# Moving a 4.5 MB cache copy from tile 1's first loads to the prompt's bias table in a hybrid decoder layer

## The chip, the core and the metric

The kernel runs on one core of one Trainium2 chip. The core has five engines, each with an instruction stream of its own: TensorE (PE) for matrix products, VectorE (DVE), ScalarE (ACT), GpSimd (POOL) and SyncE (SP). SP computes nothing here; it issues transfers. POOL issues the indirect gathers. All transfers run on the core's 16 DMA engines. The metric is the device time of one execution in microseconds (us), lower being better; a median of several executions is given.

## The reference, cut to what matters

One decoder layer is applied to a prompt of 512 rows and to a sample batch of 8 sequences with 4 new rows each:

```
mod = silu(c) @ w_ada + b_ada          # 6 x 1024 columns: shift, scale, gate, twice
h   = rms_norm(x) * (1 + sc1) + sh1
z   = h @ w_in                         # queries, three pairs of keys/values, gates, GLU input
x   = x + gt1 * ([attention(z), conv(z)] @ w_out)
h2  = rms_norm(x) * (1 + sc2) + sh2
x   = x + gt2 * peer(h2)               # 8 heads x 16 experts per row, gathered by index
```

Two of the ten outputs hold old state shifted by the four new rows:

```
win      = concatenate([cache_win, new keys/values])   # 512 + 4 rows per sequence
new_win  = win[:, 4:]                                  # 508 old rows, 4 new ones
uh       = concatenate([state_conv, u])                # 30 + 4 rows per sequence
new_conv = uh[:, 4:]                                   # 26 old rows, 4 new ones
```

The old rows (8 x 508 x 256 and 8 x 26 x 512 floats) only move from an input in device memory to an output in device memory. No engine computes on them.

## The kernel before, in words

The rows are cut into five tiles: tiles 0 to 3 are 128 prompt rows each, tile 4 the 32 sample rows. A tile passes through the input projection (`in` units, matrix products at lines 647 and 675), attention and convolution, the output projection (`wo`, line 841), the expert queries (`pq`, line 857), and the routing by which DVE finds 128 expert numbers per row. Then POOL gathers expert rows: 128 gathers per prompt tile (line 1964), each bringing 128 rows of 2048 floats, 1 MB, into one of ten buffers `expert_rows`. For each gather DVE makes a dot product (line 1920), ACT a weight and a diagonal matrix (lines 1400, 1406, 1416), and PE two sets of products (line 1053), after which the buffer is free for the next gather. While one tile's experts are gathered and summed, the next tile's projections and attention run in between, in a fixed interleaving that is worked out when the program is built. Every engine executes its own list strictly in order.

Before all that, PE computes `mod` from 24 units of `w_ada` (line 616): units 0 to 7 at the start, units 8 to 19 between the heads of tile 0's attention, units 20 to 23 ahead of tile 1.

All weights come in units of 1 MB (128 partitions x 2048 floats) through three buffers `weight_units`. SP works through one list of units: `load_unit` waits until the buffer's last user has finished and issues the load; before each unit `aside(key)` issues whatever other transfers belong at that place. So the place of a transfer in SP's list is set by the key under which it stands in `aside`. Three keys matter here: `("ada", 8)`, the ninth `w_ada` unit, where the prompt's bias table (`bias_p`, 2 MB, called `prompt_bias` in the profile) is loaded for attention at line 1626; `("ada", 9)`, which stores tile 0's new keys and values; and `("in", 1, 5)`, tile 1's first `in` unit, where tile 1's rows are loaded (`load_x`). The only wait on the copy itself is the last one of SP's program (`s_store`).

Of the kernel before, what the change touches and what calls it, by code (L numbers as in the profile page):

```python
# [19 lines left out]
DT = 4  # L20
# [10 lines left out]
CK = 31  # L31
CMP_HID = 256
WIN = 512
# [1937 lines left out]
def sp_program(e, sp):  # L1971
    io, prod = e.io, e.prod
# [36 lines left out]
    def mod_rows(dst, sem, m, i):  # L2009

        sp.wait_ge(e.s_md[m], 16)
        c = slice(m * D, (m + 1) * D)
        if i < PT:
            sp.dma_start(dst[:], e.mod_dram[0:1, c].to_broadcast([P, D])).then_inc(sem, 16)
        else:
            for b in range(NB):
                sp.dma_start(dst[b * DT:(b + 1) * DT], e.mod_dram[1 + b:2 + b, c].to_broadcast([DT, D])).then_inc(sem, 16)

    def keep_mod(m):
        if m == 2:  # L2020
            sp.wait_ge(e.s_mr, 4)
        prod.freed(sp, ("adaR", 8 + 4 * m + 3))
        c = slice(m * D, (m + 1) * D)
        sp.dma_start(e.mod_dram[:, c], e.modr_g2[:] if m == 3 else e.modr[:, c]).then_inc(e.s_md[m], 16)

    def load_x(i):
        if i:
            sp.wait_ge(e.s_h2, i)
            sp.wait_ge(e.s_xo, 16 * i)
        src = io["x_prompt"][0, i * P:(i + 1) * P, :] if i < PT else io["x_sample"].rearrange("b t d -> (b t) d")  # L2030
        sp.dma_start(e.x[0:rows(i)], src).then_inc(e.s_xl, 16)

    def store_z(i):
        sp.wait_ge(e.s_zn, 2 * i + 2)

        def put(dst, src):
            sp.dma_start(dst, src).then_inc(e.s_zo, 16)

        r = rows(i)
        if i < PT:  # L2040
            at = slice(i * P, (i + 1) * P)
            of = [io[n].rearrange("o b s a g d -> (o b s) a (g d)")[at]
                  for n in ("new_cmp_prompt", "new_sel_prompt", "new_win_prompt")]
            v = [e.v[:, i, 0], e.v[:, i, 1]]
        else:
            of = [io[n].rearrange("o b s a g d -> (o b s) a (g d)") for n in ("new_cmp_sample", "new_sel_sample")]
            v = [e.vs[:, 0], e.vs[:, 1]]
        put(of[0].rearrange("s a n -> s (a n)"), e.zc[0:r, 0:2 * P])
        put(of[1][:, 0], e.zc[0:r, 2 * P:3 * P])
        put(of[1][:, 1], v[0])  # L2050
        if i < PT:
            put(of[2][:, 0], e.zw[0:r])
            put(of[2][:, 1], v[1])
        else:
            for b in range(NB):
                new = io["new_win_sample"][0, b, WIN - DT:].rearrange("w a g d -> w a (g d)")
                put(new[:, 0], e.zw[b * DT:(b + 1) * DT])
                put(new[:, 1], v[1][b * DT:(b + 1) * DT])

    def store_new_u(i):  # L2060
        prod.freed(sp, ("new_u", i))
        if i < PT:
            sp.dma_start(io["new_conv_prompt"][0, 0], e.urow[0:CK - 1]).then_inc(e.s_uo, 16)
        else:
            for b in range(NB):
                sp.dma_start(io["new_conv_sample"][0, b, CK - 1 - DT:, :], e.urow[b * DT:(b + 1) * DT]).then_inc(e.s_uo, 16)

    def store_x1(i):
        sp.wait_ge(e.s_x1, i + 1)
        sp.dma_start(e.x1_dram[i * P:i * P + rows(i)], e.x[0:rows(i)]).then_inc(e.s_xo, 16)  # L2070

    def load_y(i):

        if i:
            sp.wait_ge(e.s_yo, 16 * i)
        sp.wait_ge(e.s_xo, 16 * (i + 1))
        sp.dma_start(e.yt[0:rows(i)], e.x1_dram[i * P:i * P + rows(i)]).then_inc(e.s_yl, 16)

    def store_y(i):
        sp.wait_ge(e.s_y, i + 1)  # L2080
        dst = io["y_prompt"][0, i * P:(i + 1) * P, :] if i < PT else io["y_sample"].rearrange("b t d -> (b t) d")
        sp.dma_start(dst, e.yt[0:rows(i)]).then_inc(e.s_yo, 16)

    def load_w1(kv):
        sp.dma_start(e.w1_s, io["w1_units"][2 * kv:2 * kv + 2].rearrange("o p (k n) -> p o k n", k=8)).then_inc(e.s_w1, 16)

    def aside(key):

        kind, i = key[0], key[1]
        if key == ("ada", 4):  # L2090
            load_x(0)
        if key == ("ada", 8):
            sp.dma_start(e.bada, io["b_ada_rows"][:, 0:3 * D].to_broadcast([NB + 1, 3 * D])).then_inc(e.s_c1, 16)
            sp.dma_start(e.bada_g2, io["b_ada_rows"][:, 3 * D:].to_broadcast([NB + 1, D])).then_inc(e.s_c1, 16)
            sp.dma_start(e.norm2, io["norm2"].to_broadcast([NB + 1, D])).then_inc(e.s_c1, 16)
            sp.dma_start(e.bias_p[:], io["bias_prompt"]).then_inc(e.s_c2, 16)
            sp.dma_start(e.ptab[:], io["page_table"].rearrange("(o b) p -> o (b p)", o=1)).then_inc(e.s_pt, 16)
        if key == ("ada", 9):
            store_z(0)
        if key == ("ada", 18):  # L2100
            keep_mod(0)
        if key == ("wo", 0, 1):
            keep_mod(1)
        if key == ("wo", 0, 2):
            keep_mod(2)
        if key == ("in", 1, 8):
            keep_mod(3)
            mod_rows(e.g2, e.s_gl, 3, 0)
            load_y(0)
        if kind == "in" and key[2] == 3 and i >= PT - 1:  # L2110
            store_new_u(i)
        if kind == "in" and key[2] == 5 and i:
            load_x(i)
            if i == 1:
                sp.dma_start(io["new_win_sample"][0, :, 0:WIN - DT].rearrange("b w a g d -> b w (a g d)"),
                             io["cache_win_kv"][0, :, DT:].rearrange("b w a g d -> b w (a g d)")).then_inc(e.s_store, 16)
                sp.dma_start(io["new_conv_sample"][0, :, 0:CK - 1 - DT, :], io["state_conv"][0, :, DT:, :]
                             ).then_inc(e.s_store, 16)
            if i == PT:
                sp.wait_ge(e.s_rt, 2 * PT - 1)  # L2120
                sp.dma_start(e.cs, io["conv_history"]).then_inc(e.s_hist, 16)
                prod.wait(sp, ("o", PT - 1, H - 1))
                sp.wait_ge(e.s_zo, 16 * e.z_stores[PT - 1])
                sp.dma_start(e.bias_s, io["bias_sample"][:, 0:PAST + WIN]).then_inc(e.s_sb, 16)
        if key == ("wo", PT - 1, 3):
            prod.freed(sp, ("s2", PT - 1, H - 1))
            load_w1(0)
        if key == ("pages", 0, 0):
            sp.wait_ge(e.s_pt, 16)
        if key == ("pages", 1, 0):  # L2130
            prod.wait(sp, ("hs", 1, 1, 1))
            load_w1(1)
        if key == ("pages", 1, 2):
            store_z(PT)
            prod.freed(sp, ("z", PT, "w"))
            sp.dma_start(e.gate_dram, e.gates[0:NS]).then_inc(e.s_gs, 16)
            sp.dma_start(e.bias_new, io["bias_sample"][:, PAST + WIN:].rearrange("p (a n) -> p a n", a=2)
                         ).then_inc(e.s_sb, 16)
            sp.wait_ge(e.s_gs, 16)
            for b in range(NB):  # L2140
                src = bass.AP(e.gate_dram.tensor, b * DT * 3 * H, [[3, H], [3 * H, DT], [1, 3]])
                sp.dma_start(e.gates_s[b % 4 * 32:(b % 4 + 1) * 32, b // 4, :], src).then_inc(e.s_gs, 16)
        if kind == "wo" and key[2] == 0:
            if 0 < i < PT:
                store_z(i)
            if i:
                sp.wait_ge(e.s_h2, i)
            if i == PT:
                prod.wait(sp, ("cs", 3))
            mod_rows(e.mod_a, e.s_ga, 0, i)  # L2150
            if i:
                mod_rows(e.mod_b, e.s_gb, 2, i)
            if i >= 2:
                store_y(i - 2)
                load_y(i - 1)
        if key == ("pq", 0, 2):
            mod_rows(e.mod_b, e.s_gb, 2, 0)
        if kind == "pq" and key[2] == SLOTS - 1:
            store_x1(i)
            mod_rows(e.mod_a, e.s_ga, 1, i)  # L2160
# [4 lines left out]
    for j, key in enumerate(e.units):  # L2165
        aside(key)
        load_unit(j, key)
# [136 lines left out]
```

## Time and profile before

| | us |
|---|---|
| median of 3 runs | 2131.38 |
| the three runs | 2132.27, 2131.38, 2120.32 |
| the profiled execution: its own time | 2122.48 |
| the profiled execution: its span | 2120.8 |
| busy in the span: PE, DVE, ACT, POOL | 1529.5, 1239.4, 781.9, 698.6 |
| bytes moved by DMA | 782.09 MB, 369 GB/s in the mean |

The span runs from the first to the last recorded instruction; 1.7 us of the execution's own time lie around it. Times inside the trace are counted from the span's start. The trace separates the gathers' queue (q0, issued by POOL) from SP's queue (q1). A row of the timeline has the start, the duration, the engine (SPq is SP issuing), the line of the program, the operation, what is written from what, and in brackets how long the engine had been idle and what ended that.

### The profile page before, as it was taken

The numbers are of one execution on the slowest core, as the hardware profiler recorded it, in microseconds if no ns is written. First come the engines' busy times: TensorE is split into PE (matmuls) and PEld (weight loads), VectorE is DVE, ScalarE is ACT, GpSimd is POOL, SyncE is SP. The second block draws the span as 40 slices with busy tenths as digits, with TensorE's granted clock in tenths as the row PEclk, the third lists the DMA queues.
The fourth block names the chain that finished last, engine by engine and source line by source line (L and its number), as shares of the span: only waits on it lengthen the run. The fifth ranks groups of instructions, "written<-read, shape, count | busy, mean of one in ns | idle before, by whom it ended". The sixth has DMA issues, their size and how long they took to land.

```text
span 2120.8 us, 29350 instructions
## 1 busy us (share of the span) xinstructions
PE 1529.5 (72%) x9952; PEld 883.9 (42%) x9952; DVE 1239.4 (58%) x3327; ACT 781.9 (37%) x2225; POOL 698.6 (33%) x611
## 2 busy tenths in 40 slices
PE   6686468777768876868795675989687776769533
PEld 4556335334534444644252353545254332436100
DVE  0151685784686884686797359653555454443754
ACT  2231154662244754255483332252412232332322
POOL 0840122332323432323434232344323333323442
PEclk7877779778978877979797797979888878878765
DMA  7764999988999978999999989999989989999996
GB/s 280 272 251 160 370 375 420 399 315 331 421 415 397 413 326 355 377 386 422 424 386 420 425 365 371 399 419 393 424 319 377 406 327 342 367 413 384 414 413 275
DMA packets 149993, 782.09 MB, mean 369 GB/s; under 512 B 17392, under 2 KB 53136, under 8 KB 60932
## 3 DMA queue, kind: packets, MB, share of 16 engines
q0 software_dynamic: 78336, 570.46, 65.5%
q1 hardware_dynamic: 71509, 209.77, 25.9%
q8 instruction: 80, 1.31, 0.2%
q14 instruction: 68, 0.56, 0.1%
HBM read 773.75 MB, written 10.99 MB: 370 GB/s over the span
## 4 chain that ended last, share of the span: by engine, by line
PE 22%; DMA 13%; DVE 8%; issue 6%; SPq 3%; ACT 3%; POOL 1%; POOLq 0%; ACTq 0%; DVEq 0%
PE bank L1053 9%; DMA expert_rows<-in_expert_uv,expert_index 8%; PE bank L930 5%; DVE expert_rows L1920 3%; PE bank L857 2%; PE bank L841 1%; SPq L2007 1%; PE bank L675 1%; SPq L2002 1%; DMA weight_units<-in_win_values 1%; DMA weight_units<-in_win_keys 1%; DMA weight_units<-in_w_out_units 1%; DMA gate_or_shift_and_scale<-mod_dram 1%; PE bank L647 1%; PE bank L1056 1%
## 5 line engine op out<-in xcount | busy, mean ns | idle before, releaser
L1964 POOL DMA_INDIRECT expert_rows<-in_expert_uv,expert_index x544 | 626.5, 1152 | 1333.9 <-PE bank L1053 1090.0
L1920 DVE CUSTOM_DVE_ANT_0 expert_rows<-expert_rows,h_rows 128x1024 f32<-128x1024 f32 x544 | 658.6, 1223 | 383.2 <-DMA expert_rows<-in_expert_uv,expert_index 376.0
L1053 PE MATMUL bank<-expert_rows,weight_diagonals 64*64 64x512 f32 x4096 | 600.6, 713 | 120.4 <-ACT weight_diagonals L1416 95.2
L1400 ACT ACTIVATE group_gelu<-group_dots 128x2 f32<-128x2 f32 x272 | 55.2, 203 | 788.0 <-DVE group_dots L1920 748.0
L1053 PEld LDWEIGHTS bank<-expert_rows,weight_diagonals 64*64 64x64 f32 x4096 | 152.4, 153 | 396.4 <-issue 223.8
L857 PEld LDWEIGHTS bank<-stage_room,weight_units 128*128 128x128 f32 x1280 | 153.6, 200 | 40.4 <-issue 31.2
L1416 ACT ACTIVATE weight_diagonals<-consts_sb,group_weights 128x64 f32<-128x64 f32 (+1 forms) x544 | 158.1, 338 | 20.0 <-PE bank L1053 2.5
L857 PE MATMUL bank<-stage_room,weight_units 128*128 128x128 f32 (+1 forms) x1280 | 160.7, 286 | 5.7 <-DMA weight_units<-in_peer_q_units 3.1
L1406 ACT ACTIVATE group_weights<-group_gelu,expert_gate 128x1 f32<-128x1 f32 x544 | 130.5, 287 | 9.4
L930 PE MATMUL bank<-weight_units,prompt_bias 128*128 128x256 f32 x512 | 129.5, 404 | 0.0
L1532 DVE SCALAR_TENSOR_TENSOR conv_out<-stage_room,small_weights,conv_out 128x128 f32<-128x128 f32 (+1 forms) x480 | 125.4, 319 | 0.0
L930 PEld LDWEIGHTS bank<-weight_units,prompt_bias 128*128 128x128 f32 x512 | 97.8, 199 | 38.8 <-issue 26.5
L841 PE MATMUL bank<-weight_units,stage_room 128*128 128x256 f32 (+1 forms) x320 | 82.3, 419 | 29.8 <-DVE stage_room L1676 15.4
L1400 ACT ACT_TABLE_LOAD x80 | 102.6, 1283 | 1.4
L675 PE MATMUL bank<-weight_units,stage_room 128*128 128x256 f32 (+1 forms) x400 | 92.5, 386 | 3.1 <-DMA weight_units<-in_w_in_units 3.1
L647 PEld LDWEIGHTS bank<-stage_room,weight_units 128*128 128x128 f32 x640 | 75.3, 197 | 23.4 <-issue 15.9
L841 PEld LDWEIGHTS bank<-weight_units,stage_room 128*128 128x128 f32 (+1 forms) x320 | 60.6, 194 | 56.0 <-DVE stage_room L1676 17.9
L675 PEld LDWEIGHTS bank<-weight_units,stage_room 128*128 128x128 f32 (+1 forms) x400 | 68.6, 176 | 33.7 <-issue 15.2
L647 PE MATMUL bank<-stage_room,weight_units 128*128 128x128 f32 (+1 forms) x640 | 78.5, 283 | 4.3 <-ACT stage_room L1118 3.8
L1056 PE MATMUL bank<-expert_rows,weight_diagonals 128*32 128x512 f32 x128 | 29.1, 1059 | 54.7 <-ACT weight_diagonals L1416 43.3
L1225 ACT ACTIVATE stage_room<-stage_room,stats 128x128 f32<-128x128 f32 (+7 forms) x96 | 44.8, 468 | 50.5 <-DVE stats L1632 50.4
L780 PE MATMUL bank<-prompt_keys_values,queries_turned 64*128 64x128 f32 (+3 forms) x128 | 56.4, 551 | 5.0 <-ACT stage_room L1238 3.4
(253 smaller groups left out, 1606.6 us busy)
## 6 DMA issues: line engine op xcount, KB each, us to landing
weight_units<-in_w_in_units SPq DMA_DIRECT2D x45, 1024.0 KB
weight_units<-in_peer_q_units SPq DMA_DIRECT2D x40, 1024.0 KB
weight_units<-in_w_ada_units SPq DMA_DIRECT2D x24, 1024.0 KB
weight_units<-in_w_out_units SPq DMA_DIRECT2D x20, 1024.0 KB
weight_units<-in_w_units SPq DMA_DIRECT2D x16, 1024.0 KB
expert_rows<-in_expert_uv,expert_index POOLq DMA_INDIRECT x544
weight_units<-in_cmp_pages SPq DMA_DIRECT2D x128, 64.0 KB
gate_or_shift_and_scale<-mod_dram SPq DMA_DIRECT2D x12, 512.0 KB
```

Source lines behind the costliest of these rows:

```text
L647: last = mm(out[:, a * P:a * P + r], w[:, k, a * P:(a + 1) * P], hT(i, k), start=(k == 0), stop=(k == KD - 1))
L675: last = mm(out[0:r, c * 256:(c + 1) * 256], hT(i, k), w[:, k], start=(k == 0), stop=(k == KD - 1))
L841: last = mm(out[0:r, 0:256], e.catT[:, k, 0:r], w[:, k], start=(k == 0), stop=(k == KD - 1))
L857: last = mm(out[:, c:c + r], w[:, k, a * P:(a + 1) * P], e.h2T[:, k, 0:r], start=(k == 0), stop=(k == KD - 1))
L930: last = mm(dst, e.w1_s[:, one, s, hh * P:(hh + 1) * P], w[:, :, :, s], start=False, stop=(one == 1 and s == 7))
L1053: last = mm(e.bank[2 * a + c][o * HD:(o + 1) * HD, :], e.diag[ps, m % (NG * GR)], e.ring[ps, m % RING, cs], start=first, stop=final)
L1400: do(e.act_v[:, p], e.dots[:, p], ACT.Gelu_apprx_tanh).then_inc(e.s_gelu, 1)
L1406: do(e.wv[:, p, j:j + 1], e.act_v[:, p, j:j + 1], ACT.Copy, scale=e.gsm[:, i % 2, o + j:o + j + 1]).then_inc(e.s_w, 1)
L1416: do(e.diag[:, p * GR + j, 0:unit.shape[1]], unit, ACT.Copy, scale=e.wv[:, p, j:j + 1]).then_inc(e.s_d, 1)
L1532: ins = vec.scalar_tensor_tensor(out, src, w[:, ct, k:k + 1], out, ALU.mult, ALU.add)
L1920: vec.tensor_tensor_reduce(out=row, in0=row, in1=e.h2[:, i % 2], scale=1.0, scalar=0.0, op0=ALU.mult, op1=ALU.add, accum_out=e.dots[:, q % ...
L1964: pool.indirect_dma_start(e.ring[:, n % RING], None, e.io["expert_uv"], bass.IndirectOffsetOnAxis(ap=e.eidx[:, i % 2, j:j + 1], axis=0)).t ...
```

## The change

The two transfers that copy old window rows and old convolution rows from input to output move up in SP's list, from `("in", 1, 5)`, behind the load of tile 1's rows, to `("ada", 8)`, behind the bias table and the page numbers. Nothing else differs.

```diff
             sp.dma_start(e.bias_p[:], io["bias_prompt"]).then_inc(e.s_c2, 16)
             sp.dma_start(e.ptab[:], io["page_table"].rearrange("(o b) p -> o (b p)", o=1)).then_inc(e.s_pt, 16)
+            sp.dma_start(io["new_win_sample"][0, :, 0:WIN - DT].rearrange("b w a g d -> b w (a g d)"),
+                         io["cache_win_kv"][0, :, DT:].rearrange("b w a g d -> b w (a g d)")).then_inc(e.s_store, 16)
+            sp.dma_start(io["new_conv_sample"][0, :, 0:CK - 1 - DT, :], io["state_conv"][0, :, DT:, :]
+                         ).then_inc(e.s_store, 16)
         if key == ("ada", 9):
             store_z(0)
...
         if kind == "in" and key[2] == 5 and i:
             load_x(i)
-            if i == 1:
-                sp.dma_start(io["new_win_sample"][0, :, 0:WIN - DT].rearrange("b w a g d -> b w (a g d)"),
-                             io["cache_win_kv"][0, :, DT:].rearrange("b w a g d -> b w (a g d)")).then_inc(e.s_store, 16)
-                sp.dma_start(io["new_conv_sample"][0, :, 0:CK - 1 - DT, :], io["state_conv"][0, :, DT:, :]
-                             ).then_inc(e.s_store, 16)
```

SP's list with the change, from the bias table on (`weight_units<-in_w_ada_units` are `w_ada` units 8 and following, `out_new_cmp_prompt` and its neighbours the stores of tile 0's keys and values):

```order
L2096 DMA prompt_bias<-in_bias_prompt 128x4096
L2097 DMA page_ids<-in_page_table 1x64
L2098 DMA out_new_win_sample<-in_cache_win_kv 8x8x16256
L2100 DMA out_new_conv_sample<-in_state_conv 8x13312
L1981 DMA weight_units<-in_w_ada_units 128x2048
L2037 DMA out_new_cmp_prompt<-stage_room 128x256
```

The copy now stands between the bias table and `w_ada` unit 8, and so ahead of everything that SP issues for the rest of tile 0's attention.

SP's list at the old place, as the difference between the two programs (minus is before, plus is with the change; `x_rows` is tile 1's rows, `weight_units<-in_w_in_units` tile 1's first `in` units):

```order
 L1981 DMA weight_units<-in_w_ada_units 128x2048 x4
 L2031 DMA x_rows<-in_x_prompt 128x1024
-L2115 DMA out_new_win_sample<-in_cache_win_kv 8x8x16256
-L2117 DMA out_new_conv_sample<-in_state_conv 8x13312
 L1983 DMA weight_units<-in_w_in_units 128x2048 x3
 L2024 DMA mod_dram<-y_rows 9x1024
```

Tile 1's `in` units now follow its rows directly. The lists of PE, DVE, ACT and POOL are the same in both programs.

## Rows read from the trace of the kernel before

**Rows 1.** The page, 40 slices of the span: busy share of the DMA engines, tenths.

```profile
DMA  7764999988999978999999989999989989999996
```

**Rows 2.** Windows: stretch and length, busy us (instructions) per engine, PE's clock, DMA share, GB/s.

```profile
95.00:105.00 10.00, 3.79 (x24) 3.37 (x24) 3.23 (x8) 3.79 (x8) 9.37 (x9) 0.50 0.97 397
105.00:115.00 10.00, 7.60 (x32) 6.68 (x33) 4.19 (x23) 5.08 (x21) 9.37 (x9) 0.50 0.02 7
115.00:121.00 6.00, 6.00 (x35) 4.39 (x35) 5.61 (x19) 2.50 (x13) 5.61 (x6) 0.50 0.00 0
127.00:155.00 28.00, 23.87 (x234) 13.98 (x234) 16.23 (x64) 8.27 (x36) 6.44 (x6) 1.00 0.97 369
243.00:262.00 19.00, 1.87 (x4) 0.40 (x4) 1.76 (x11) 0.00 (x0) 9.47 (x10) 0.50 0.98 407
272.00:278.00 6.00, 1.23 (x6) 1.23 (x7) 4.36 (x22) 3.25 (x5) 0.00 (x0) 0.50 0.51 213
280.00:380.00 100.00, 77.75 (x559) 47.02 (x555) 66.77 (x167) 48.84 (x123) 28.18 (x27) 0.88 1.00 414
```

**Rows 3.** DMA view, whole span: issues, count, KB each, us from issue to landing.

```profile
out_new_win_sample<-in_cache_win_kv SPq DMA_DIRECT2D x1, 4064.0 KB
...
prompt_bias<-in_bias_prompt SPq DMA_DIRECT2D x1, 2048.0 KB, 11.7
...
out_new_conv_sample<-in_state_conv SPq DMA_DIRECT2D x1, 416.0 KB
```

**Rows 4.** Timeline: three issues of SP: start, duration, queue, line, transfer.

```profile
86.03 0.39 SPq L2096 DMA_DIRECT2D prompt_bias<-in_bias_prompt  x1
...
86.89 0.63 SPq L1981 DMA_DIRECT2D weight_units<-in_w_ada_units  x1
...
233.54 0.86 SPq L2115 DMA_DIRECT2D out_new_win_sample<-in_cache_win_kv  x1
```

**Rows 5.** Timeline, 242 to 284 us: first gather, first dot products, tile 1's start.

```profile
242.85 1.14 POOL L1964 DMA_INDIRECT expert_rows<-in_expert_uv,expert_index  x1 [108.95 <-DVE expert_index L1766]
...
263.70 1.23 DVE L1920 CUSTOM_DVE_ANT_0 expert_rows<-expert_rows,h_rows 128x1024 f32<-128x1024 f32 x1 [18.91 <-DMA expert_rows<-in_expert_uv,expert_index]
...
268.69 1.23 DVE L1920 CUSTOM_DVE_ANT_0 expert_rows<-expert_rows,h_rows 128x1024 f32<-128x1024 f32 x1 [1.16 <-DMA expert_rows<-in_expert_uv,expert_index]
...
271.26 1.04 ACT L1108 ACTIVATE stage_room<-x_rows 128x1024 f32<-128x1024 f32 x1
...
273.58 1.22 DVE L1920 CUSTOM_DVE_ANT_0 expert_rows<-expert_rows,h_rows 128x1024 f32<-128x1024 f32 x1 [1.36 <-DMA expert_rows<-in_expert_uv,expert_index]
...
276.77 1.97 PE L632 MATMUL bank<-consts_sb,stage_room 128*128 128x128 f32 x8 [31.01 <-DVE stage_room L1483]
...
278.36 1.23 DVE L1920 CUSTOM_DVE_ANT_0 expert_rows<-expert_rows,h_rows 128x1024 f32<-128x1024 f32 x1 [0.60 <-DMA expert_rows<-in_expert_uv,expert_index]
...
283.18 3.84 PE L647 MATMUL bank<-stage_room,weight_units 128*128 128x128 f32 x32 [0.82 <-ACT stage_room L1118]
```

**Rows 6.** DMA view, gathers' queue in 244:246, 246:248, 248:250: packets, MB, share.

```profile
q0 software_dynamic: 6, 0.05, 18.7%
...
q0 software_dynamic: 37, 0.30, 40.9%
...
q0 software_dynamic: 65, 0.47, 55.8%
```

**Rows 7.** DMA view, SP's queue in 254:258: packets, MB, share of 16 engines.

```profile
q1 hardware_dynamic: 11, 0.72, 41.4%
```

**Rows 8.** Timeline, 107 to 130 us: bias table's first use, `w_ada` units 8, 9, 11.

```profile
107.78 0.29 DVE L1626 CUSTOM_DVE_ANT_0 stage_room<-bank,prompt_bias 128x128 f32<-128x128 f32 x1 [2.35 <-PE bank L780]
...
118.33 1.93 PE L616 MATMUL bank<-weight_units,y_half_sums 128*32 128x256 f32 x16
...
121.57 1.93 PE L616 MATMUL bank<-weight_units,y_half_sums 128*32 128x256 f32 x16
...
127.86 1.07 PE L616 MATMUL bank<-weight_units,y_half_sums 128*32 128x256 f32 x16
```

## The prediction, written before the changed kernel ran

> **What bounds the kernel now.** I read the slices of the page first: from the fifth slice to the last but one the DMA engines are busy seven tenths of the time or more, mostly nine, and before that they are not [rows 1]. So transfers press nearly everywhere, with holes in the first 212 us. Then I went through the two places of the change in windows. At the new place the engines carry 397 GB/s until 105 us and then next to nothing until 121 us, 7 and 0 GB/s [rows 2]: the three unit buffers are full and SP waits for PE. At the old place it is the reverse: from 243 to 262 us the DMA engines are at 0.98 while PE works 1.87 of 19 us and ACT not at all [rows 2]. The timeline says what everyone waits for there: POOL issues tile 0's first gather at 242.85, and DVE, which stands in front of its first dot product, gets the rows at 263.70 after 18.91 us of idleness; the next three dot products wait 1.16, 1.36 and 0.60 us for their rows, and PE, idle for 31.01 us, starts tile 1 at 276.77 behind DVE's and ACT's lists [rows 5]. The copy was issued at 233.54, ahead of all that [rows 4].
>
> **How the copy does that.** It is 4064 + 416 KB [rows 3], 4.59 MB. From 272 to 278 us, with more gathers outstanding, the engines are at a share of 0.51 and carry 213 GB/s [rows 2]: half of the engines have run out of work and the other half have a backlog. The outermost dimension of the copy is 8, as the order of SP's list shows, so I take it that it lies on 8 engines. On these it needs 4.59 MB / 213 GB/s = 21.5 us. In that time a gather, which needs all 16 engines, is half done: its queue moves 0.05, 0.30 and 0.47 MB in the three pairs of microseconds from 244 on [rows 6], so the 0.52 MB that the free half owes the first gather are through at about 249, and the other 0.52 MB come when the copy ends. SP's queue still moves 0.72 MB from 254 to 258 [rows 7].
>
> **The gain at the old place.** Without the copy both halves go like the free half, whose engines carried their share of tile 1's `in` units too. The first dot product starts near 249.8 (249 and a little for the landing) in place of 263.70: 13.9 us. The three following waits fall away as far as the rows of gathers 2 to 4 are there when DVE comes, one 1 MB gather per 2.5 us at 414 GB/s [rows 2] against the 3.8 us and more that DVE has between its dot products: 1.16 + 1.36 + 0.60 = 3.1 us [rows 5]. PE's start of tile 1 hangs on the first two of these, since DVE normalizes tile 1's rows behind its third dot product, and its `in` products on the third as well, through ACT, which stands behind the second pair's dots: 283.18 becomes about 266 [rows 5]. What is late next is the routing work on DVE itself, unchanged. Gain: 17 us. The lower bound is the first wait alone, 13.9. The upper bound is the whole 21.5 us: if the gathers' backlog on the slow half, not yet worked off at 283, still holds the stretch from 280 on, where the DMA share is 1.00 [rows 2]. I take 17, which the row of PE's own start is nearest to. Behind 283 us each engine's list is the same and nothing is tied to an outside clock, so I let the shift run through to the end. SP's own 0.9 us of issuing goes away there too, hidden by the x load's flight.
>
> **The cost at the new place.** The bias table lands at 86.03 + 11.7 = 97.7 [rows 3, 4]; it stands ahead of the copy, and its first user comes at 107.78 [rows 8], so 10 us cover it. The copy's data can flow from about 96.2, when the table's last bytes leave the queue, to 96.2 + 21.5 = 117.7. Unit 8 of `w_ada`, behind it on its 8 engines, needs 0.52 MB / 213 GB/s = 2.5 us more and about 1 us to land: 121.2. PE wants it at 118.33 [rows 8]: 2.9 us late. The stores of tile 0's keys (half of 0.4 MB, 0.9 us) and unit 9 follow at 121.1 + 2.5 + 1 = 124.6, wanted at 121.57 + 2.9 = 124.5: nothing more. Unit 11, which SP issues when unit 8 is used, is wanted at 127.86 + 2.9 and there at about 129. Behind PE's wait for unit 8 stand the next attention products on its list, and DVE and ACT wait for those, so the 2.9 us go through; POOL's convolution (5.61 of 6 us busy at 115 to 121 [rows 2]) is not touched. From below the cost is 0, if the copy flows sooner. From above: SP's queue at 254 to 258 moved 0.72 MB in 4 us, 180 GB/s [rows 7], which makes the copy 25.5 us and the delay 7. PE's clock is added to that: it is at its lower level, 1.2 GHz, until 121 and at 2.4 GHz from 127 on [rows 2]; a `w_ada` unit takes 1.93 us at the one and 1.07 at the other [rows 8]. If PE's pause put off the rise by 6 us beyond the shift, the 5 us of PE work in them (23.87 of 28 us are busy [rows 2]) would cost 0.8 times as much again, 4 us. I take 3 and keep 0 to 11.
>
> That cost rests on unit 8 not passing the copy on its 8 engines; no row shows a unit of SP's queue behind a transfer of this kind by itself. The Trainium skill ("DMA: Bandwidth & Descriptors", section on queues, rings and completion order) says that on each DMA engine the descriptors of one queue are consumed in ring order, which speaks against the change: no later unit can pass the copy on its engines. By that rule the cost is the 3 us above; if units could pass, it would be 0 and the net 17.
>
> **Sum.** -17 + 3 = -14 us. A check by the slow half of the engines alone: the hole that the copy fills, 105 to 121 us [rows 2], is 16 us long, less what the late units open again. The profiled execution's own time of 2122.48 gives 2108; it lies 8.9 us under the median of the runs, 2131.38, which gives 2117. The runs lie at two levels, so I predict a time between: **2112 us**.
>
> **Rivals.** (a) *The backlog counts in full*, chance 0.17. For it: DMA share 1.00 from 280 to 380 [rows 2]. Against it: PE is busy 78 of those 100 us, and the gathers wait for its buffers too. Net -21.5 + 3 or a little better, 2103 to 2112. (b) *The first gather is late for another reason*, or the copy uses all engines; then only its bytes count, 4.59 MB / 414 GB/s = 11.1 us, and at the new place it would end at 107, early enough for everyone. Net -11 us, 2111 to 2120; chance 0.15. For it: ten gathers are outstanding at once. Against it: the share of 0.51 and the first gather's two halves. The Trainium skill, same page and section, says that an engine takes turns between its queues, a packet at a time; with packets of one size the gather would have had every second turn and landed near 249 beside the copy. The row of 263.70 disagrees unless the copy's packets are far larger. (c) *Slower:* the copy by itself, read from and written to device memory at once, runs at half the rate, 107 GB/s. It then ends at 139, unit 8 lands at about 142 and PE stands still for 24 us before unit 8, in the middle of tile 0's attention; net +7, 2129 to 2138. It decides from a rate of 125 GB/s downwards, where the delay reaches 17 us. Against it: the 180 GB/s that the queue had beside gathers [rows 7]. Chance 0.05. (d) *Nothing changes*, because the order of issue is not the order of flow: 2122 to 2131, chance 0.03. My forecast has 0.60.
>
> **How the numbers follow.** A measurement of this kernel can tell about 1% from no change, 21 us. The forecast by itself spans -19 to -7 us, 2103 to 2124 over both levels of the runs; with the scatter of the runs about a fifth of its 0.60 passes 1%, 0.13. Of (a) 0.13 do, of (b) 0.02. Faster by over 1%: 0.28. Slower by over 1% needs (c) at its worst: 0.03. The rest, 0.69, is within 1%. The range is 2097 to 2127: below it reaches (a) with the low level of the runs, above it takes in (b) and the dear end of the forecast and leaves out (c) and part of (d).
>
> **What would show it.** Right: the first dot product waits 3 to 6 us for its rows and no longer 18.91; PE's idle time before tile 1 falls from 31 to about 15 us; there is no stretch near 275 with the DMA share at a half; from 98 to 118 the share is about a half at some 210 GB/s; PE waits some 3 us for unit 8 of `w_ada`. Wrong: a wait over 8 us at unit 8, a late bias table at line 1626, a first gather that still takes 20 us, or a gain at 283 us that the stretch behind it gives back.

## The result and the profile after

The changed kernel takes **2119.28 us** in the median of 20 runs (2107.51 to 2136.17). The kernel before, run beside it, takes 2136.86 us in the median of 20 (2120.32 to 2149.67). The ratio is 0.9951, with a 95% interval of 0.9932 to 0.9969: faster by 0.49%, 10.5 us (6.6 to 14.5). The two medians lie further apart, 17.6 us or 0.8%. I go by the ratio, the only one of the two that has an interval; by either the change is within 1%, and it is a gain.

The three runs that were shown before had a median of 2131.38, 5.5 us under that of the 20. The profiled execution of before, 2122.48 us, lies 14 us under its median; the profiled one of after, 2118.48 (span 2116.8), lies at its median. So the two traces differ at their ends by only 4.0 us, and the last instruction is the wrong place to compare them. I compare the start of the same gather instead, well before the scatter of single executions has grown.

The page of after, the DMA engines' busy share in 40 slices, against [rows 1]:

```profile
DMA  7774899988999898999999988999989988999996
```

A slice is 53 us long. The third, from 106 us, rose from 6 to 7 tenths, since the copy now lies there; the fifth, in which tile 0's gathers begin, fell from 9 to 8; behind it four slices differ by a tenth or two, far from either place of the copy. So the change has to be looked for at these two places. They are in the windows (stretch and length; busy us and instructions of PE, PEld, DVE, ACT, POOL; PE's clock; DMA share; GB/s), against [rows 2]:

```profile
95.00:105.00 10.00, 3.60 (x24) 3.09 (x24) 3.49 (x8) 3.68 (x8) 9.37 (x9) 0.50 0.90 378
105.00:115.00 10.00, 5.81 (x24) 4.80 (x24) 3.56 (x21) 3.72 (x14) 9.37 (x9) 0.50 0.64 247
115.00:125.00 10.00, 1.17 (x5) 1.05 (x5) 0.00 (x0) 1.74 (x9) 9.37 (x9) 0.50 0.49 189
137.00:165.00 28.00, 24.75 (x244) 14.23 (x236) 14.37 (x64) 8.79 (x36) 0.00 (x0) 1.00 0.96 380
256.00:275.00 19.00, 3.00 (x10) 1.55 (x11) 13.40 (x64) 5.17 (x10) 10.40 (x10) 0.51 1.01 414
272.00:280.00 8.00, 4.72 (x26) 2.56 (x27) 7.86 (x35) 5.51 (x16) 1.38 (x1) 0.69 1.01 427
280.00:380.00 100.00, 80.74 (x583) 48.71 (x583) 68.47 (x174) 49.23 (x125) 30.82 (x30) 0.90 1.01 425
```

At the new place the DMA engines now run at a half and more from 105 to 125 us; before, they had stood nearly idle until 121. But PE does 1.17 us of work and DVE none in the ten microseconds from 115 on; before, PE was busy all six microseconds from 115 to 121. At the old place the half-share stretch around 275 us is gone: 1.01 and 427 GB/s where it was 0.51 and 213.

The timeline of after at the new place: start, duration, engine, line, operation, tile, and in brackets the idle time ahead with what ended it.

```profile
87.14 0.86 SPq L2098 DMA_DIRECT2D out_new_win_sample<-in_cache_win_kv  x1
...
88.76 0.44 SPq L1981 DMA_DIRECT2D weight_units<-in_w_ada_units  x1
...
91.15 0.43 SPq L2037 DMA_DIRECT2D out_new_win_prompt<-prompt_keys_values  x1
...
110.41 0.19 ACT L1225 ACTIVATION_READ_ACCUMULATOR stage_room<-stage_room,stats 128x1 f32 x1
...
123.26 0.37 ACT L1238 COPY stage_room<-bank 128x256 f32<-128x256 f32 x1 [12.66 <-DMA out_new_win_prompt<-prompt_keys_values]
...
123.83 1.12 PE L800 MATMUL bank<-prompt_keys_values,stage_room 128*128 128x64 f32 x4 [11.42 <-ACT stage_room L1242]
...
129.06 1.94 PE L616 MATMUL bank<-weight_units,y_half_sums 128*32 128x256 f32 x16
```

The same copy of ACT in the kernel before, without a wait:

```profile
111.36 0.37 ACT L1238 COPY stage_room<-bank 128x256 f32<-128x256 f32 x1
```

Here is the cost. ACT stands still for 12.66 us at line 1238, and what ends it is a *store*: the last of the five transfers of line 2037 that carry tile 0's new keys and values out. PE stands 11.42 us behind ACT, and `w_ada` unit 8 is used at 129.06 in place of 118.33 [rows 8] with no wait of its own. It had been ready: for units 8 and 9 the DMA view gives a median of 33.7 us from issue to landing, and for unit 8 alone 33.4, 88.76 + 33.4 = 122.2. ACT's wait is plain in the code:

```
1228:        def turned(h):
1229:            if h == 0:
1230:                act.wait_ge(e.s_zo, 16 * e.z_stores[i])
            ...
```

The stage buffer into which ACT puts the turned attention weights shares its room with keys and values that three of the five stores read, and the wait counts all five, so ACT may write only when the last is through. Before, the stores had no copy ahead of them, and the wait was met when ACT came to it at 111.36.

The timeline of after at the old place, against [rows 5]:

```profile
255.96 1.14 POOL L1964 DMA_INDIRECT expert_rows<-in_expert_uv,expert_index  x1 [121.87 <-DVE expert_index L1766]
...
263.26 1.23 DVE L1920 CUSTOM_DVE_ANT_0 expert_rows<-expert_rows,h_rows 128x1024 f32<-128x1024 f32 x1 [5.36 <-DMA expert_rows<-in_expert_uv,expert_index]
...
267.12 1.23 DVE L1920 CUSTOM_DVE_ANT_0 expert_rows<-expert_rows,h_rows 128x1024 f32<-128x1024 f32 x1
...
273.87 1.97 PE L632 MATMUL bank<-consts_sb,stage_room 128*128 128x128 f32 x8 [15.01 <-DVE stage_room L1483]
...
279.71 3.84 PE L647 MATMUL bank<-stage_room,weight_units 128*128 128x128 f32 x32 [1.41 <-ACT stage_room L1118]
...
308.41 0.94 POOL L1964 DMA_INDIRECT expert_rows<-in_expert_uv,expert_index  x1 [3.07 <-PE bank L1053]
...
695.23 1.07 POOL L1964 DMA_INDIRECT expert_rows<-in_expert_uv,expert_index  x1 [0.30 <-issue]
```

The first gather is issued 13.1 us later than before, but its rows are there 7.3 us after the issue in place of 20.9, the second dot product no longer waits, and PE begins tile 1 17.91 us after the first gather's issue in place of 33.92. The last two rows are gathers 20 and 128, counted from 0 (128 is tile 1's first). The same two in the kernel before:

```profile
317.69 1.99 POOL L1964 DMA_INDIRECT expert_rows<-in_expert_uv,expert_index  x1 [9.03 <-PE bank L1053]
...
706.12 1.07 POOL L1964 DMA_INDIRECT expert_rows<-in_expert_uv,expert_index  x1 [0.30 <-issue]
```

The lead is 9.3 us at the one and 10.9 at the other, against 3.5 us at tile 1's `in` products (279.71 in place of 283.18). So there are two terms, a loss of 13 us ahead of the first gather and a gain of about 24 behind it, and the experiments take them apart.

### The profile page after: what moved, and what is told of

Read it like the earlier page. It is cut to its first block, busy times and chain, and to the rows that moved or that the text cites. A ratio compares the mean times of both kernels' runs of the same rounds, so it can differ in the third digit from the quotient of the medians.

```text
span 2116.8 us, 29350 instructions
## 1 busy us (share of the span) xinstructions
PE 1542.8 (73%) x9952; PEld 895.6 (42%) x9952; DVE 1239.0 (59%) x3327; ACT 781.8 (37%) x2225; POOL 707.0 (33%) x611
## 4 chain that ended last, share of the span: by engine, by line
PE 22%; DMA 13%; DVE 8%; issue 5%; SPq 3%; ACT 3%; POOL 1%; POOLq 0%; ACTq 0%; DVEq 0%
PE bank L1053 9%; DMA expert_rows<-in_expert_uv,expert_index 8%; PE bank L930 5%; DVE expert_rows L1920 3%; PE bank L857 2%; DMA weight_units<-in_w_out_units 1%; SPq L2007 1%; SPq L2002 1%; PE bank L675 1%; DMA weight_units<-in_win_keys 1%; DMA weight_units<-in_win_values 1%; PE bank L841 1%; PE bank L1008 1%; DMA weight_units<-in_w_in_units 1%; PE bank L647 1%
## 5 line engine op out<-in xcount | busy, mean ns | idle before, releaser
L1964 POOL DMA_INDIRECT expert_rows<-in_expert_uv,expert_index x544 | 635.1, 1168 | 1321.0 <-PE bank L1053 1066.4
## 6 DMA issues: line engine op xcount, KB each, us to landing
weight_units<-in_w_out_units SPq DMA_DIRECT2D x20, 1024.0 KB, 12.5
```

Source lines behind the costliest of these rows:

```text
L1964: pool.indirect_dma_start(e.ring[:, n % RING], None, e.io["expert_uv"], bass.IndirectOffsetOnAxis(ap=e.eidx[:, i % 2, j:j + 1], axis=0)).t ...
```

## The experiments

All ran in five rounds beside the kernel before. Diffs are against the changed kernel. Theory A: the loss is ACT's wait for the stores, which stand behind the copy on SP's queue. Its rival, theory B: the loss is the late `w_ada` unit 8, as predicted, or the attention stage itself running slower beside the copy. On the gain: either it ends at tile 1's start, or the backlog that the copy leaves on half of the DMA engines counts until the end of tile 0's gathers.

The table anticipates the results, so that each experiment can be short. It gives the issue time of the n-th gather of line 1964, as a difference to before in us, from the traces (before: 242.85, 317.69, 540.12 and 706.12), and the time of the runs.

| kernel | n = 0 | n = 20 | n = 80 | n = 128 | 128 less 0 | ratio to before, 95% |
|---|---|---|---|---|---|---|
| the change | +13.1 | -9.3 | -11.5 | -10.9 | -24.0 | 0.9951 [0.9932, 0.9969] |
| stores_ahead | +7.9 | -13.4 | -17.7 | -19.3 | -27.2 | 0.9932 [0.9890, 0.9974] |
| behind_unit10 | +4.3 | -16.0 | -21.6 | -20.7 | -25.0 | 0.9888 [0.9851, 0.9925] |
| no_copy | -0.6 | -20.6 | -26.0 | -24.5 | -23.9 | 0.9890 [0.9854, 0.9925] |
| wide_old_place | -0.4 | -8.4 | -12.6 | -12.0 | -11.6 | 0.9959 [0.9928, 0.9991] |
| wide_new_place | +4.1 | -16.1 | -21.5 | -20.5 | -24.6 | 0.9871 [0.9821, 0.9922] |
| wide_behind10 | +1.1 | -19.5 | -24.5 | -24.0 | -25.1 | 0.9898 [0.9839, 0.9956] |

These are single traces. The stretch from the end of tile 0's attention to the first gather, where no kernel differs from another, took 88.2 to 91.5 us in them, so a difference of 3 us in the table means nothing; and all rows are differences to one trace of before, so what that one had by chance stands in every row. The column "128 less 0" is the gain behind the first gather, and n = 0 the cost ahead of it.

### Stores ahead of the copy

```diff
             sp.dma_start(e.ptab[:], io["page_table"].rearrange("(o b) p -> o (b p)", o=1)).then_inc(e.s_pt, 16)
+            store_z(0)
             sp.dma_start(io["new_win_sample"][0, :, 0:WIN - DT].rearrange("b w a g d -> b w (a g d)"),
...
-        if key == ("ada", 9):
-            store_z(0)
```

> The change with tile 0's key and value stores issued ahead of the copy in place of behind it; unit 8 of w_ada stays behind the copy. Theory A (the loss at the new place is ACT's wait for those stores, which ACT needs before it may overwrite the buffer that they read): the 12.7 us wait of ACT at line 1238 is gone, PE takes unit 8 at about 122 us (landing 33.7 us after its issue as in the changed kernel, in place of 118.33 before and 129.06 in the change), the first gather goes out at about 247, PE starts tile 1 at about 265 in place of 276.77, and the time is 0.994 of before. Rival B (the late units themselves, or PE's clock, carry the loss): PE takes unit 8 no earlier than 127, the first gather goes out at 254 or later, time as with the change, 0.995 to 0.998.

Measured: 2115.87 us, ratio 0.9932. The timeline of stores_ahead:

```profile
110.75 0.35 ACT L1238 COPY stage_room<-bank 128x256 f32<-128x256 f32 x1
...
123.51 1.93 PE L616 MATMUL bank<-weight_units,y_half_sums 128*32 128x256 f32 x16 [5.92 <-issue]
...
250.77 1.14 POOL L1964 DMA_INDIRECT expert_rows<-in_expert_uv,expert_index  x1 [116.41 <-DVE expert_index L1766]
...
268.61 1.97 PE L632 MATMUL bank<-consts_sb,stage_room 128*128 128x128 f32 x8 [14.93 <-DVE stage_room L1483]
```

ACT no longer waits: with the five stores ahead of the copy the 12.66 us are gone, though the copy still moves at the same time. With that wait gone, the term that was predicted appears: PE now waits for unit 8, which it uses at 123.51, 5.2 us after 118.33. The row's "issue" names no releaser, so that this is a wait for the unit's load is inferred from its place behind the copy. The first gather comes at 250.77, 3.8 us later than expected, and tile 1 with it. Attention ends 5.2 us late (PE's line 821 at 159.67 in place of 154.48), as unit 8 says, and the rest is inside the 3 us that the following stretch scatters by. The runs alone do not tell this kernel from the change; their intervals overlap. The traces do.

### The copy behind unit 10

```diff
+        if key == ("ada", 9):
+            store_z(0)
+        if key == ("ada", 11):
             sp.dma_start(io["new_win_sample"][0, :, 0:WIN - DT].rearrange("b w a g d -> b w (a g d)"),
                          io["cache_win_kv"][0, :, DT:].rearrange("b w a g d -> b w (a g d)")).then_inc(e.s_store, 16)
...
-        if key == ("ada", 9):
-            store_z(0)
```

> The copy issued behind w_ada unit 10, the last load that finds a free buffer before SP waits for PE, so behind the bias table, the stores and units 8 to 10. Theory A: ACT does not wait at line 1238, PE takes unit 8 at 118 to 119; the copy flows from about 105 to 127 and delays unit 11 alone, by 2 to 4 us; first gather at 246, PE starts tile 1 at 263; 0.993 to 0.994 of before, the best place of the hole. Rival B (the copy costs 10 us or more in the hole wherever it stands, by contention): first gather at 253 or later, 0.996 or above.

Measured: 2108.86 us, ratio 0.9888. Units 8 to 10 and the stores now stand ahead of the copy. ACT's line 1238 starts at 110.56 without waiting, unit 8 is used at 117.33 and unit 9 at 120.57. Unit 11 is the first behind the copy. The timeline and a window of behind_unit10, with the same window of before as its last row:

```profile
130.53 1.94 PE L616 MATMUL bank<-weight_units,y_half_sums 128*32 128x256 f32 x16 [4.25 <-DMA weight_units<-in_w_ada_units]
...
247.16 1.14 POOL L1964 DMA_INDIRECT expert_rows<-in_expert_uv,expert_index  x1 [112.97 <-DVE expert_index L1766]
```

```profile
105.00:127.00 22.00, 19.62 (x112) 14.11 (x112) 11.96 (x52) 9.89 (x43) 20.59 (x19) 0.58 0.62 251
...
105.00:127.00 22.00, 19.60 (x108) 13.70 (x108) 11.06 (x49) 9.83 (x43) 20.59 (x19) 0.52 0.25 86
```

The lateness only moved from unit 8 to unit 11, and there it costs 4.25 us. PE works 19.62 of the 22 us in which the copy flows, with 112 instructions; without the copy it worked 19.60, with 108. That the attention stage itself runs slower beside the copy is thereby refuted: it is held up only by what it waits for on that queue. The first gather and tile 1's start came 1 to 3 us later than expected, but the ratio is better than the 0.993 to 0.994: that had been reckoned with the predicted gain of 17 us.

### No copy at all

This kernel leaves the old rows of the two outputs unwritten, and SP does not wait for them at its end.

```diff
-            sp.dma_start(io["new_win_sample"][0, :, 0:WIN - DT].rearrange("b w a g d -> b w (a g d)"),
-                         io["cache_win_kv"][0, :, DT:].rearrange("b w a g d -> b w (a g d)")).then_inc(e.s_store, 16)
-            sp.dma_start(io["new_conv_sample"][0, :, 0:CK - 1 - DT, :], io["state_conv"][0, :, DT:, :]
-                         ).then_inc(e.s_store, 16)
...
-    sp.wait_ge(e.s_store, 32)
```

> The copy is left out, and with it the old rows of new_win_sample and new_conv_sample; a bound for every place of the copy. Theory A (the copy at the old place costs 16 to 17 us at the first dot products, and the shift runs through to the end): first gather at 243, first dot product 5 to 7 us later, PE starts tile 1 at 260 to 261, and the time is 0.991 to 0.993 of before. Rival C (what is gained before 283 us is given back later, since the gathers fill the DMA engines anyway): PE starts tile 1 at 260 as well, but the time is 0.996 or above.

Measured: 2108.94 us, ratio 0.9890. The timeline of no_copy:

```profile
250.34 1.22 DVE L1920 CUSTOM_DVE_ANT_0 expert_rows<-expert_rows,h_rows 128x1024 f32<-128x1024 f32 x1 [6.13 <-DMA expert_rows<-in_expert_uv,expert_index]
...
260.95 1.97 PE L632 MATMUL bank<-consts_sb,stage_room 128*128 128x128 f32 x8 [15.78 <-DVE stage_room L1483]
...
681.57 1.07 POOL L1964 DMA_INDIRECT expert_rows<-in_expert_uv,expert_index  x1 [0.30 <-issue]
```

This is the bound for every place of the copy. At tile 1's start the lead is 276.77 - 260.95 = 15.8 us; at gather 128 it is 24.5. The last 9 us come behind 283 us. Nothing of it is given back: over the whole execution the ratio is worth 23.5 us (16 to 31), more than 0.991 to 0.993, the expected ratio, would be. So the copy in its old place costs about 24 us, not only what is seen at tile 1's start. One stretch behind 283 us, first before, then no_copy:

```profile
280.00:290.00 10.00, 9.18 (x70) 5.58 (x63) 9.68 (x31) 7.30 (x20) 2.74 (x3) 0.85 0.90 342
...
280.00:290.00 10.00, 9.44 (x82) 6.40 (x80) 8.30 (x19) 5.70 (x11) 3.50 (x4) 1.00 1.02 426
```

Before, the DMA engines still moved 342 GB/s there in place of 426, with PE already busy 9.18 of 10 us. So the holes in the transfers reach past tile 1's start; with the copy on 16 engines, in the experiment below, this stretch has none (1.01). They are worth a few microseconds; not all of the last 9 is traced to a row.

### The copy on 16 engines in the old place

The two transfers are cut so that their outermost dimension is 16 in place of 8; the bytes and the place in SP's list are those of the kernel before. The contiguous pieces become half as long, 32,512 in place of 65,024 bytes for the window rows.

```diff
...
+            if i == 1:
+                sp.dma_start(io["new_win_sample"][0, :, 0:WIN - DT].rearrange("b w a g d -> b (w a g d)").rearrange("b (k n) -> k b n", k=16),
+                             io["cache_win_kv"][0, :, DT:].rearrange("b w a g d -> b (w a g d)").rearrange("b (k n) -> k b n", k=16)).then_inc(e.s_store, 16)
...
```

> The copy at its old place, with its access pattern turned so that the outermost dimension is 16 in place of 8 (pieces of half the length, the same bytes). Theory A (the copy lay on 8 of the 16 engines): all 16 carry it, it takes about 11 us in place of 21.5, the DMA share nowhere falls to a half between 270 and 280, the first dot product comes at 253 to 256 in place of 263.70, PE starts tile 1 at 266 to 269, 0.995 to 0.997 of before. Rival D (bytes alone count, or the engines are chosen otherwise): first dot product at 262 or later, time 0.998 to 1.002.

Measured: 2124.83 us, ratio 0.9959. The timeline and two windows of wide_old_place:

```profile
255.48 1.23 DVE L1920 CUSTOM_DVE_ANT_0 expert_rows<-expert_rows,h_rows 128x1024 f32<-128x1024 f32 x1 [11.04 <-DMA expert_rows<-in_expert_uv,expert_index]
...
694.16 1.08 POOL L1964 DMA_INDIRECT expert_rows<-in_expert_uv,expert_index  x1 [0.30 <-issue]
```

```profile
262.00:272.00 10.00, 3.77 (x20) 2.23 (x24) 7.79 (x36) 5.42 (x12) 0.00 (x0) 0.50 1.02 429
272.00:278.00 6.00, 4.46 (x41) 3.38 (x33) 5.90 (x18) 3.39 (x11) 2.64 (x2) 0.96 1.01 426
```

The half-share stretch of [rows 2] is gone with the cut alone: 1.01 and 426 GB/s from 272 to 278 us in place of 0.51 and 213. The first wait falls from 18.91 to 11.04 us. So the copy did lie on half of the engines. The shorter pieces came with the cut and were not tried by themselves; but pieces of another length would leave as many bytes on each of eight engines, and with them the half share. The Trainium skill ("DMA: Bandwidth & Descriptors", section on why a DMA increments its semaphore by 16) says that a transfer issued like this one uses the largest number of engines, up to 16, that divides the slowest dimension of both its sides. The trace agrees: 8 gave a share of a half, 16 the full share. The gain is 12.0 us at gather 128, half of no_copy's 24.5. The other half, 12.5 us between these two kernels, is what the copy costs on all engines in a stretch in which they are all busy. The traces have a record of each packet, and the copy's own come near both costs: before, they keep eight engines busy for 21.4 us each and run from 238.1 to 262.4 us; here, they keep sixteen busy for 12.4 us each. That is more than half of 21.4: an engine moved 27 GB/s of the copy there and 23 here.

### The copy on 16 engines in the new place

The change's place, with the two transfers cut as in the experiment above.

```diff
-            sp.dma_start(io["new_win_sample"][0, :, 0:WIN - DT].rearrange("b w a g d -> b w (a g d)"),
-                         io["cache_win_kv"][0, :, DT:].rearrange("b w a g d -> b w (a g d)")).then_inc(e.s_store, 16)
...
+            sp.dma_start(io["new_win_sample"][0, :, 0:WIN - DT].rearrange("b w a g d -> b (w a g d)").rearrange("b (k n) -> k b n", k=16),
+                         io["cache_win_kv"][0, :, DT:].rearrange("b w a g d -> b (w a g d)").rearrange("b (k n) -> k b n", k=16)).then_inc(e.s_store, 16)
...
```

> The change's place, with the copy's outermost dimension 16 in place of 8. Theory A (the loss there is the length of the copy on 8 engines, carried to ACT by the stores and to PE by unit 8 behind it): all 16 engines carry the copy, from about 97 to 108; the stores are through near 110, ACT waits 0 to 2 us at line 1238 in place of 12.7, unit 8 is there by 113, before PE wants it at about 117; the first gather goes out at 242 to 245, PE starts tile 1 at 261 to 264, time 0.988 to 0.991 of before, like the kernel without the copy. Rival B (the loss comes from traffic beside attention, whatever engines carry it): first gather at 250 or later, 0.994 or above.

Measured: 2105.59 us, ratio 0.9871. The timeline of wide_new_place:

```profile
115.79 0.37 ACT L1238 COPY stage_room<-bank 128x256 f32<-128x256 f32 x1 [4.72 <-DMA out_new_win_prompt<-prompt_keys_values]
...
121.59 1.94 PE L616 MATMUL bank<-weight_units,y_half_sums 128*32 128x256 f32 x16
```

The stores are through at 115.8 in place of 123.3, and ACT waits 4.72 us in place of 12.66. A wait of 0 to 2 us had been expected, with the stores through near 110: a miss. From the DMA view of wide_new_place:

```profile
out_new_conv_sample<-in_state_conv SPq DMA_DIRECT2D x1, 416.0 KB, 22.6
```

The copy's second transfer, issued at 88.41, landed at 111.0 and not at 108. Unit 8, another 1 MB, stands between it and the stores in SP's list, which the expectation left out. What is left of ACT's wait is again ended by the same store. The first gather was expected at 242 to 245 and came at 246.94, tile 1's start at 261 to 264 and came at 265.53; both are late by less than that wait. The delay follows the time at which the stores land, as theory A wants it.

### The copy on 16 engines behind unit 10

The two edits together.

```diff
+        if key == ("ada", 11):
+            sp.dma_start(io["new_win_sample"][0, :, 0:WIN - DT].rearrange("b w a g d -> b (w a g d)").rearrange("b (k n) -> k b n", k=16),
+                         io["cache_win_kv"][0, :, DT:].rearrange("b w a g d -> b (w a g d)").rearrange("b (k n) -> k b n", k=16)).then_inc(e.s_store, 16)
...
```

> The copy behind unit 10 of w_ada and on 16 engines. Theory A: it flows from about 105 to 116, before SP issues unit 11 at 120, so nothing waits for it; first gather at 242 to 243, PE starts tile 1 at 260 to 262, 0.988 to 0.991 of before, no better than the same place on 8 engines could be by 4 us. Rival B (the 4 us by which the convolution's product at line 821 came later with the copy on 8 engines behind unit 10 were contention and not unit 11 behind the copy): first gather at 246 or later again.

Measured: 2116.14 us, ratio 0.9898. The timeline and a window of wide_behind10:

```profile
110.69 0.35 ACT L1238 COPY stage_room<-bank 128x256 f32<-128x256 f32 x1
...
243.97 1.14 POOL L1964 DMA_INDIRECT expert_rows<-in_expert_uv,expert_index  x1 [109.63 <-DVE expert_index L1766]
...
682.10 1.07 POOL L1964 DMA_INDIRECT expert_rows<-in_expert_uv,expert_index  x1 [0.30 <-issue]
```

```profile
105.00:115.00 10.00, 8.30 (x37) 7.38 (x37) 4.50 (x24) 5.75 (x24) 9.37 (x9) 0.50 1.03 388
```

ACT does not wait, unit 8 is used at 117.46, attention ends at 153.25, 1.2 us before that of the kernel before, and the first gather is issued at 243.97. The lead at gather 128 is 24.0 us, that of no copy. In the trace this place costs nothing. In the runs it is not told from wide_new_place, behind_unit10 or no_copy, whose intervals all overlap. These places, which all write everything (wide_new_place, behind_unit10 and this one), beat both the kernel before and, by their ratios, the changed one; only behind_unit10 and wide_new_place do so with intervals that lie clear of the change's [0.9932, 0.9969].

## Why the prediction was right and wrong

**The sum and the time.** Forecast: -17 + 3 = -14 us, 2112 us, within 1%. Measured: a ratio worth -10.5 us (-14.5 to -6.6), 2119.28 us, within the stated range. But the sum came near by luck, because two of its terms were wrong in opposite directions: the cost is 13 us, not 3, and the gain about 24, not 17. The time is 7 us above the forecast, which was set between 2108, from the profiled execution, and 2117, from the median of three runs; both starting times lay under the median of 20 runs of before. Against that median, 2136.86, a time of 2112 asks for a gain of 25 us, more than twice what the ratio gives.

**What bounds the kernel, and what the copy does.** Right. The half-share stretch is gone in the changed kernel, and it goes with the cut of the copy alone in wide_old_place, so the eight engines are shown. The first wait fell to 5.36 us, within the 3 to 6 that were named. PE's idle time ahead of tile 1 fell to 15.01, where about 15 was named. From the first gather's issue to PE's start of tile 1 the gain is 33.92 - 17.91 = 16.0 us, and to the `in` products 16.6, where the waits of the prediction add up to 16.4 and 17.0. Two readings were loose and change no term: the first two slices of [rows 1] stand at seven tenths too, and DVE has 3.5 us, not 3.8 and more, between its second and third dot product of [rows 5].

**The gain behind 283 us: the failed size.** The prediction let the shift run through unchanged from there and gave the other case, the backlog that counts in full, a chance of 0.17. The lead grows from tile 1's start on, by about 8 us until gather 128, in the changed kernel as in no_copy. In no_copy the gain is 24 us; the 21.5 that were the upper bound, which the copy's packets confirm (21.4 us on each of eight engines), come within the scatter of it. What spoke against it, that PE was busy 78 of 100 us and the gathers wait for its buffers too, held less than the DMA share of 1.00 in the same row [rows 2]. After, the same stretch moves 425 GB/s in place of 414, with PE busy 80.74 us in place of 77.75. DVE's waits behind 283 us, and not only the first four, show that this stretch waits for transfers: from 283 to 345 us it waited for gathered rows nine more times before, 15.5 us in all.

**The cost at the new place: the failed step.** The delivery times were nearly right: unit 8 lands at 122.2, where 121.2 was worked out, and the stores are through at about 123 and unit 9 at 125.7, where 124.6 was the bound. The bias table is not late: DVE uses it at 106.94. The failed step is the sentence that the stores and unit 9 cost "nothing more". It asked what the stores take from the queue, 0.9 us, and not who waits for them to end. ACT does, at 111 us, seven microseconds ahead of PE's use of unit 8 at 118, so the same lateness costs 10.0 us by the end of attention and 13 by the first gather, and not 3. The wait could be read in the kernel at line 1230; in the trace of before it left no idle time, since it was met when ACT came to it. The wait that was predicted, PE's for unit 8, is real but hidden behind it: with the stores ahead of the copy it shows, at 5.2 us, and the whole cost is then 5 to 8. The upper bound of 11 lay under the measured 13 for the same reason.

**The order of the queue.** No unit landed ahead of the copy: unit 8, 1 MB, took 33.4 us from issue to landing, and what was put ahead of the copy was never late. The rule of the Trainium skill that the prediction weighed ("DMA: Bandwidth & Descriptors", queues, rings and completion order), by which an engine takes a queue's descriptors in their order, agrees with these rows.

**The clock.** No loss beyond the shift: PE's granted clock is at 1.00 (2.4 GHz) from 137 to 165 us with 24.75 us of work, as from 127 to 155 before with 23.87; the attention stage came 10 us later, and so did the rise.

**The rivals.** (a) is the mechanism that came, with its gain at 24 us for 21.5; its net of about -18 was not reached, because the cost had been taken as 3 there as well. (b) is refuted as a cause by wide_old_place: the half share was real. But its price, bytes by the full rate, 11.1 us, is close to what a copy on all engines costs in that place, 12. The condition that the prediction left open there, far larger packets of the copy, is met: 0.72 MB in 11 packets are 65 KB each [rows 7], against 8 KB of the gather, 0.30 MB in 37 [rows 6]. (c) had the right consequence, a long stop of PE in the midst of attention, from a cause that did not occur: the copy's packets run from 96.4 to 119.0 us in the changed kernel, 202 GB/s on the average and not 107. A stop of 12 us came from ACT's wait. (At 125 GB/s its delay would have been 18 us, not 17.) (d) is refuted: the waits moved with the place of the copy, and the interval of the ratio leaves out 1.

**What stays open.** Why the first gather loses 3 us more than attention's 10.0 (that stretch scatters as much between single traces), where all of the last 9 us of the gain lie, why an engine moves less of the copy per microsecond when it is cut in sixteen, and which of the three best places is best: their intervals overlap.

## What to carry to other kernels

When a large transfer moves ahead of others on the same queue, list every wait on each transfer that it now precedes, the stores above all: a wait that guards the reuse of a buffer leaves no row in the trace as long as it is met, so read it in the code with the time at which its engine gets there. Put a copy that nobody waits for behind everything that is needed soon, and where transfers bound, give it an outermost dimension of 16, so that no half of the engines is left with all of it. And price a transfer in a stretch that DMA bounds at its whole time on the busiest engines, not at the first wait that it is seen to cause.

## What the runs showed of the hardware

A copy from device memory to device memory whose outermost dimension is 8 took half of the DMA engines and cost 24 us of a stretch that transfers bound; the same 4.59 MB with an outermost dimension of 16 cost 12. While it flowed on half of the engines, a 1 MB gather that was issued behind it needed 20.9 us until its rows were used, and 7.2 to 8.1 in the six kernels that had taken the copy away from there; the copy's packets were 65 KB and the gather's 8 KB. Moved under work that does not wait for its queue, it slowed nothing: PE was busy for 19.62 of 22 us beside it, and with 16 engines attention ended no later than before.
